# Meta keys moved beside the frame keys, two gate half columns moved into the first attention units, the residual rows loaded by SyncE

## What was changed

Four things. The keys of the meta tokens are copied to columns 0 to 15 of `kT`, ahead of the frame keys, so that one product per head covers both in blocks 0 to 2 (block 3 has one product fewer). The gate half columns 0 and 1 run in units 0 and 1, in PSUM bank 5; each later gate half column is two numbers ahead in its unit, while the output half columns stay. The splits of weight columns 3 to 9, which ran at the end of units 8, 10, ... 20, run at the end of units 7, 9, ... 19. Behind the units one gate half column is left ahead of the output half columns where three were. And x is loaded by SyncE right ahead of the first expert matrices, with one semaphore per tile, where GpSimd loaded it with one for all and the expert matrices waited for it.

```diff
-GATES_FROM = 4
-GATES_IN_UNITS = NU - GATES_FROM
+OUTS_FROM = 4
+OUTS_IN_UNITS = NU - OUTS_FROM
+EARLY_GATES = 2
+
+
+def gate_of_unit(n):
+
+    if n < EARLY_GATES:
+        return n
+    return n - OUTS_FROM + EARLY_GATES if OUTS_FROM <= n <= NU else None
...
         def gate_bank(f):
 
-            return banks(7 if f < GATES_IN_UNITS + 2 or f % 2 == 0 else 3, 0, HALF_TOK)
+            if f < EARLY_GATES:
+                return banks(5, 0, HALF_TOK)
+            return banks(7 if f < OUTS_IN_UNITS + EARLY_GATES or f % 2 == 0 else 3, 0, HALF_TOK)
 
         def out_bank(f):
 
-            return banks(6 if f < GATES_IN_UNITS or f % 2 == 0 else 4, 0, HALF_TOK)
+            return banks(6 if f < OUTS_IN_UNITS or f % 2 == 0 else 4, 0, HALF_TOK)
...
             h_rows = hn_dram.rearrange("(t h) n -> t (h n)", h=2)
             sp.wait_ge(g_made, 2 * COLS)
             sp.wait_ge(p_made, 2 * COLS)
-            sp.wait_ge(h_loaded, 16 * TILES)
+            for t in range(TILES):
+                source = x_prompt[0, t * P:(t + 1) * P, :] if t < FRAME_TILES else x_sample[0]
+                sp.dma_start(h[0:TOK_ROWS[t], t, :], source).then_inc(h_loaded[t], 16)
             load_third("gate", 0)
             load_third("up", 0)
...
-            pool.wait_ge(p_made, 2 * COLS)
-            for t in range(FRAME_TILES):
-                pool.dma_start(h[:, t, :], x_prompt[0, t * P:(t + 1) * P, :]).then_inc(h_loaded, 16)
-            pool.dma_start(h[0:SAMP, FRAME_TILES, :], x_sample[0]).then_inc(h_loaded, 16)
...
                     sigmoids(n)
-                if GATES_FROM <= n <= NU:
-                    gate_out(n - GATES_FROM)
+                if gate_of_unit(n) is not None:
+                    gate_out(gate_of_unit(n))
                 if 1 <= n <= NU:
                     transposed(n - 1)
                 if n < KW:
                     mixed(n)
-                if n == GATES_FROM:
+                if n == OUTS_FROM:
                     columns_high(2)
-                if n >= 8 and n % 2 == 0 and n // 2 - 1 <= 9:
-                    columns_high(n // 2 - 1)
+                if n >= 7 and n % 2 == 1 and n // 2 <= 9:
+                    columns_high(n // 2)
...
-            gate_out(2 * KD + 1)
+            gate_out(OUTS_IN_UNITS + EARLY_GATES + 1)
...
-                if m > KD:
+                if m > KD + 1:
...
-                if f == 0:
+                if f == EARLY_GATES:
                     pe.wait_ge(mix_out, KW)
-                elif f < GATES_IN_UNITS + 3:
+                elif 0 < f < OUTS_IN_UNITS + EARLY_GATES + 1:
                     pe.wait_ge(g_out, f)
-                else:
+                elif f > 0:
                     pe.wait_ge(g_out, f - 1)
...
                 if f == 0:
                     pe.wait_ge(mixed_low, KW)
-                elif f < GATES_IN_UNITS + 1:
+                elif f < OUTS_IN_UNITS + 1:
                     pe.wait_ge(merged, f)
                 else:
                     pe.wait_ge(merged, f - 1)
...
                     if b == FRAME_TILES - 1:
                         if n >= TILES:
                             pe.wait_ge(AT_out, n - FRAME_TILES + 1)
-                        cut = BANK - META
-                        score(starts[0] + BANK, 0, cut, SEQ)
-                        score(starts[0], 0, TOK, ALL)
-                        score(starts[0] + META, 0, 0, cut)
-                        score(starts[1] + META, 1, 0, SEQ)
+                        score(starts[0] + BANK, 0, BANK, META + SEQ)
+                        score(starts[0], 0, 0, BANK)
+                        score(starts[1] + META, 1, META, META + SEQ)
                         at = starts[0] + META + b * P
                         masked(at, 0, P - META)
                         masked(at, P - META, P).then_inc(z_made, 1)
                         masked(starts[1] + META + b * P, 0, P)
                         pe.wait_ge(z_made, Z_BEFORE[n] + 1)
-                        score(starts[1], 1, TOK, ALL).then_inc(z_made, 1)
+                        score(starts[1], 1, 0, META).then_inc(z_made, 1)
                     else:
                         for hh in range(2):
-                            score(starts[hh], hh, TOK, ALL)
-                        for hh in range(2):
-                            score(starts[hh] + META, hh, 0, P * (b + 1))
+                            score(starts[hh], hh, 0, KEYS[b])
...
                     pe.wait_ge(pv_out, n)
+                else:
+                    pe.wait_ge(g_out, EARLY_GATES)
...
-                if GATES_FROM <= n <= NU:
-                    gate_half(n - GATES_FROM)
+                if gate_of_unit(n) is not None:
+                    gate_half(gate_of_unit(n))
                 if n >= 2:
                     values(n - 2)
                 if 1 <= n <= NU:
                     turn(n - 1)
-                if GATES_FROM <= n < NU:
-                    out_half(n - GATES_FROM)
-                elif n == NU:
-                    gate_half(GATES_IN_UNITS + 1)
-
-            for f in (2 * KD + 2, 2 * KD + 3):
-                gate_half(f)
+                if OUTS_FROM <= n < NU:
+                    out_half(n - OUTS_FROM)
+
+            gate_half(OUTS_IN_UNITS + EARLY_GATES + 1)
             for m in range(KD, COLS):
...
-                dve.tensor_copy(kT[:, :, c:c + n],
-                                ps[:, t, :].rearrange("p (j n) -> p j n", j=PAIRS)[:, :, 0:n]).then_inc(kT_out, 1)
+                turned_keys = ps[:, t, :].rearrange("p (j n) -> p j n", j=PAIRS)
+                if t == FRAME_TILES:
+                    dve.tensor_copy(kT[:, :, 0:META], turned_keys[:, :, SAMP:SM])
+                    n = SAMP
+                dve.tensor_copy(kT[:, :, META + c:META + c + n], turned_keys[:, :, 0:n]).then_inc(kT_out, 1)
...
-                if n == GATES_FROM:
+                if n == OUTS_FROM:
                     columns_low(2)
-                if n >= 8 and n % 2 == 0 and n // 2 - 1 <= 9:
-                    columns_low(n // 2 - 1)
-                if GATES_FROM <= n < NU:
-                    branch_half(n - GATES_FROM)
+                if n >= 7 and n % 2 == 1 and n // 2 <= 9:
+                    columns_low(n // 2)
+                if OUTS_FROM <= n < NU:
+                    branch_half(n - OUTS_FROM)
...
-            dve.wait_ge(h_loaded, 16 * TILES)
-
             def take_half(part):
                 j, t = part // TILES, part % TILES
                 n = TOK_ROWS[t]
+                if j == 0:
+                    dve.wait_ge(h_loaded[t], 16)
                 dve.wait_ge(o_made, part + 1)
                 dve.tensor_tensor(h[0:n, t, j * BANK:(j + 1) * BANK], h[0:n, t, j * BANK:(j + 1) * BANK],
```

More of the change, by code:

```diff
@@ L315, in build @@
         pastv_loaded = sem("pastv_loaded")
-        h_loaded = sem("h_loaded")
+        h_loaded = [sem(f"h_loaded{t}") for t in range(TILES)]
         gain_e_loaded = sem("gain_e_loaded")
@@ L1268, in scores @@
                                   skip_group_check=True)
-                        pe.matmul(banks(1, 0, SAMP, SAMP, s * SAMP), q, kT[rows, pair, SEQ:TOK], start=True, stop=False,
+                        pe.matmul(banks(1, 0, SAMP, SAMP, s * SAMP), q, kT[rows, pair, META + SEQ:], start=True, stop=False,
                                   skip_group_check=True)
```

## The computation

```python
def trunk_layer(h, ...):                      # 512 frames behind 16 meta tokens, and 64 sample rows; D_MODEL 1024
    hn = rms_norm(h, norm_mix)
    u, q, k, v, g_pool, g_sb = jnp.split(hn @ w_in, IN_SPLITS, axis=-1)
    q, k = per-head rms_norm of q and k       # 8 heads of 64
    pool_out = multiscale_pool(u, ...)
    sb_out = stick_breaking(q, k, v)          # strictly causal: z = q k^T / 8, sigmoid, reverse cumulative product, @ v
    merged = sigmoid(g_pool) * (pool_out @ w_pool_out) + sigmoid(g_sb) * (sb_out @ w_sb_out)
    h = h + merged @ w_o
    return h + hier_moe(rms_norm(h, norm_ffn), ...)   # 32 experts, 3 matrices of 1024x512 each, top 2 per token
```

## Where the time went without the edit

| what | before |
|---|---|
| time, median of 3 | 960.99 us (960.41 to 965.71) |
| span of the profiled execution (taken by the profiler, beside its own time above) | 959.3 us |
| TensorE busy | 826.4 us (86%) |
| TensorE busy in 200 to 360 us | 160.0 of 160 us |
| DMA share, 450 to 930 us | 1.00 or more in each stretch read |
| expert matrices: first issue; the load that waits for all of `merged @ w_o` | 380.64 us; 445.73 us |

### One profiled run, no edit

One profiled execution on the slowest core, in us unless ns is written; L12 is line 12 of the kernel. 1 busy time (PEld: TensorE's weight loads), 2 busy tenths in 40 slices (PEclk: granted clock), 3 DMA queues, 4 the chain that ended last, 5 costly groups with the idle time before them and its releaser, 6 DMA issues. The chain is left out here.

```text
span 959.3 us, 11008 instructions
## 1 busy us (share of the span) xinstructions
PE 826.4 (86%) x4614; PEld 523.8 (55%) x4614; DVE 271.4 (28%) x530; ACT 213.5 (22%) x396; POOL 127.4 (13%) x140
## 2 busy tenths in 40 slices
PE   5999988999999999996699998878777777786983
PEld 3787875888889998885333333333232323232331
DVE  5654158445454454126210011011010100110100
ACT  4423145444354333124000000000000000000000
POOL 5010024000000001000121222121111111211110
PEclk9999999999999999998799999899999999999998
DMA  9132212121213443575999999999999999999991
GB/s 283 60 139 88 66 33 98 34 68 33 67 33 100 144 132 121 242 289 186 422 408 412 414 413 412 407 415 408 416 411 417 412 419 410 414 409 415 408 401 22
DMA packets 70321, 251.29 MB, mean 262 GB/s; under 512 B 7681, under 2 KB 32305, under 8 KB 45696
## 3 DMA queue, kind: packets, MB, share of 16 engines
q1 hardware_dynamic: 58880, 231.29, 60.4%
q0 software_dynamic: 10352, 19.30, 7.2%
q10 hardware_dynamic: 1040, 0.00, 0.1%
HBM read 242.30 MB, written 15.59 MB: 269 GB/s over the span
## 5 line engine op out<-in xcount | busy, mean ns | idle before, releaser
L1491 PE MATMUL ps<-whole,xT 128*64 128x512 f32 x1024 | 244.4, 632 | 51.2 <-issue 50.3
L1491 PEld LDWEIGHTS ps<-whole,xT 128*64 128x64 f32 x1024 | 89.3, 146 | 203.7 <-issue 203.7
L1928 DVE SCALAR_TENSOR_TENSOR hid<-ps,wgt,silu 128x256 f32<-128x256 f32 x32 | 15.5, 484 | 427.9 <-ACT silu L1057 427.9
L1512 PE MATMUL ps<-whole,hidT 128*64 128x512 f32 x512 | 116.9, 597 | 18.0 <-issue 16.9
L1512 PEld LDWEIGHTS ps<-whole,hidT 128*64 128x64 f32 x512 | 40.2, 136 | 72.7 <-issue 72.0
L1144 PE MATMUL ps<-hn_hi,gate_high 128*128 128x288 f32 x256 | 77.2, 301 | 1.5 <-ACT mixedT L964 1.5
L1144 PE MATMUL ps<-hn_hi,gate_low 128*128 128x288 f32 x256 | 75.7, 296 | 0.0
L1144 PE MATMUL ps<-hn_lo,gate_high 128*128 128x288 f32 x256 | 75.5, 295 | 0.0
L779 POOL DMA_INDIRECT out_y_dram<-yb,idx x32 | 50.5, 1577 | 182.7 <-ACT yb L1061 171.2
L1057 ACT ACTIVATE silu<-ps,wgt 128x256 f32<-128x256 f32 x32 | 15.2, 475 | 260.5 <-PE ps L1491 260.5
L772 POOL DMA_INDIRECT xg<-hn_dram,idx x32 | 33.7, 1052 | 235.7 <-PE ps L1475 208.2
(11 more groups left out here) (265 smaller groups left out, 1140.8 us busy)
## 6 DMA issues: line engine op xcount, KB each, us to landing
whole<-in_w_gate_dram SPq DMA_DIRECT2D x31, 2048.0 KB, 35.0
whole<-in_w_up_dram SPq DMA_DIRECT2D x31, 2048.0 KB, 35.1
whole<-in_w_down_dram SPq DMA_DIRECT2D x31, 2048.0 KB, 35.0
gate_raw<-in_w_in_dram SPq DMA_DIRECT2D x16, 512.0 KB, 4.2
ring<-in_w_in_dram SPq DMA_DIRECT2D x3, 2048.0 KB, 8.5
ring<-in_w_o_dram SPq DMA_DIRECT2D x2, 2048.0 KB, 7.9
xr<-in_x_prompt_dram SPq DMA_DIRECT2D x4, 512.0 KB, 9.6
ring<-in_w_in_dram SPq DMA_DIRECT2D x4, 512.0 KB, 7.6
```

The lines of the kernel that those rows point to most:

```text
L1491: last = pe.matmul(out, xT[:, odd, k % (KD // 2), k // (KD // 2), :], w, start=(k == 0), stop=(k == KD - 1), skip_group_check=True)
L1512: last = pe.matmul(banks(6 + odd, 0, BANK, SLOTS, s * SLOTS), hidT[:, k % (KF // 2), k // (KF // 2), :], w[:, k, s * HALF_D:(s + 1) * HALF ...
```

## Timing with the edit

The kernel needs nearly the same time, 0.47% more.

| what | before | after |
|---|---|---|
| time, median of the 11 runs of each made side by side | 961.42 us | 966.39 us (964.85 to 967.36) |
| ratio, 95% interval | | 1.0047 (1.0033 to 1.0061) |
| span of the profiled execution | 959.3 us | 964.1 us |
| first of the loads that wait for all of `merged @ w_o` | 445.73 us | 452.10 us |

What follows compares the result with a forecast made beforehand. The prediction took TensorE's queue to set the end up to about 445 us. Gates 4.8 + scores 3.3 + x 2.3 - splits 4.4 - hand-over 4.4 = 1.6 us gained, so 959 us, range 953 to 965 us.

Steps and rivals of the forecast that it cites:

- What bounds the kernel: Up to about 445 us TensorE sets the end; what its queue gains by then should reach the end one to one.
- Gates moved: Two gate half columns leave TensorE's full stretch, 6.8 us; the early units grow by 2 us; gain 4.8 us.
- Scores: In the score products on TensorE, 28 products of 16 columns (56 records) go, which saves 3.3 us.
- x: VectorE's wait for the last tile of x goes, with tiles of their own and SyncE's loads: 2.3 us gained.
- Splits: In seven units the next gate half needs the split just made: waits of 0 to 2 us, 4.4 us lost.
- Hand-over behind the units: Behind the units one gate half column, not three, covers the attention output's copies: about 4.4 us of new wait.

## Review

### Why the prediction was wrong: two terms were sized too small, and behind both waits the clock was down

The measured outcome has one main cause: with two gate half columns moved to the front, TensorE waits in the units for weight splits that had a whole unit of slack before (5.8 us in five waits), and behind the units for the copies of the attention output (4.0 us), and behind the longest of the five and behind the 4.0 us it ran at half clock (1.6 us more each). With the moved gates, the splits and the filler put back, and the joined scores and the new loads of x kept, the kernel took 0.9951 of the time of before, against 1.0047 with the whole change. With the moved gates kept and only two orders changed (ScalarE and VectorE split the weights ahead of their copies out of PSUM, the one of AT, the turned attention weights, among them; the copies of the attention output ahead of the gate read behind the units), it took 0.9926.

Point by point, where the prediction had 1.6 us gained and the traces show the end of the front part, the first load of an expert matrix that waits for all of `merged @ w_o`, 6.4 us later (452.10 against 445.73 us):

- **What bounds the kernel, TensorE's queue up to about 445 us with every us passed on to the end: right in the main.** The 6.4 us passed on: each of the experts 0 to 9 began its last products 6.5 us later than before. In the measured medians 5.0 us are left. In the traces the distance leaves 6.3 to 6.7 us only in the last eight experts (4.5 to 8.7 us there, 4.9 us at the end); as one execution of each was traced, why is open.
- **Gates moved, 6.8 us out and 2 us of growth in the early units, 4.8 us gained: right.** The growth is 2.3 us (gate half column of unit 4 at 164.75 against 162.45 us), the two half columns are 6.6 us, so 4.3 us. The prediction did not name one part of what absorbed them: before, TensorE ran at half clock behind its 2.32 us wait in unit 1 (granted clock 0.57 in 144 to 147 us), and with gate work in that place the clock is 1.00 in the same stretch.
- **Scores, 3.3 us: too large.** With the gates put back, the stretch from the gate half column of unit 4 to the start of `merged @ w_o` was 2.4 us shorter than before (205.7 against 208.1 us). What the sum left out is that 7 of the 28 products lie ahead of it, in units 0 to 3, where TensorE waits for ScalarE and VectorE: from the first scores to that gate half column it took 23.96 us with the joined scores and 23.97 us before, so a quarter of the price bought nothing. The other three quarters, 2.5 us, agree with the 2.4 us measured.
- **x, a wait of 2.3 us for its last tile that goes: right.** From the start of `merged @ w_o` to the loads the kernel after takes 73.0 us, before 75.2 us. VectorE now comes to the first addition straight from its split of `w_o`.
- **Splits, 0 to 2 us of wait in each of seven units, 4.4 us in all: the failing step.** The traces show 5.8 us in five waits, up to 2.3 us, and some 0.9 us more in restarts (the first two products behind such a wait start 0.24 us apart, not 0.13 us). The mechanism was as told, a split that ends some 3.8 us behind the turn, longer than TensorE's work up to the next gate; in the row are ScalarE's copy of AT and both splits. The last one is the longest, as no scores lie ahead of the gate half column of unit 20. What was not in the sum at all is the clock: behind that 2.3 us wait 24 products took 4.9 us instead of 3.3 us, so 1.6 us more. In all 8.3 us instead of 4.4 us. With the splits alone moved ahead of the copies, the load came 7.8 us earlier, 7.2 us counted from the first scores, while the half clock behind the units cost 1.2 us more; so the order of the splits was worth 8.4 us.
- **Hand-over behind the units, 4.4 us of wait for the copies of the attention output: the wait right, the term too small.** The wait itself was 4.0 us, and 0.8 us came on for AT ahead of unit 19's values, which a second gate half column had covered (read from the order of the queue; no run put it back alone). Behind it TensorE ran at half clock from 315 to 318 us, 1.6 us more. In all with restarts 6.8 us. With the copies put ahead of the gate read, the load came 4.7 us earlier, 4.4 us counted from the first scores, and a new wait of 1.1 us took part of it: 5.5 us, where the wait and the half clock were 5.6 us.

By the terms: 2.3 (early units) - 6.6 (two half columns) - 2.4 (scores) - 2.2 (x) + 8.3 (splits) + 6.8 (hand-over) = 6.2 us, against 6.4 us measured. Of the 8 us between forecast and trace, 3.9 us are the splits and 2.4 us the hand-over, and 3.2 us of these are the clock alone, which was in the sum at nothing.

The range of 953 to 965 us was too narrow above for that. The trace before showed the danger in two places: behind the 2.32 us wait in unit 1 (0.57 in 144 to 147 us), and in 450 to 470 us, where TensorE waits for the router (0.50 to 0.57). The Trainium skill, "TensorE: Matmul & The Clock Gate", section "HAM oscillation — how this bites in real kernels", says that idle gaps between bursts of matmuls drop the clock to half; by that rule the 4.0 us wait should be priced beyond its length, and the trace agrees (granted clock 0.50 in 315 to 318 us, behind that wait). The gaps that the section describes are longer than 2.3 us, so for the shorter wait the measurement decides: 24 products behind it took 4.9 us instead of 3.3 us.

### What to carry to other kernels

When filler work moves from one stage to another, ask of each stage that it leaves what it was hiding; and when a product comes one step earlier in the order, follow the whole chain of its operand's preparation on the other engines, in queue order, to the last semaphore. If the preparation stands behind something that itself waits for TensorE, put it into the idle time ahead of that: here the same work in another order (both the splits and the output copies) turned 1.0047 into 0.9926. And price a wait on TensorE like these two (2.3 and 4.0 us in a full stretch) by more than its length: here 1.6 us came on top of each, and in another kernel 2.8 us on top of the longer one.

### What the runs showed of the hardware that was not expected

- The clock fell for short waits. A wait of 2.3 us in an otherwise full stretch was followed by about 3.4 us at half clock (products 0.24 us apart instead of 0.13), in both kernels that had this wait, and the 2.32 us wait of unit 1 in the kernel before by a granted clock of 0.57 in 144 to 147 us. Waits of 0.5 to 1.6 us in the units, between full stretches, were followed by none (1.00 in each stretch read behind them).
- The price of the same wait is not fixed. The 4.0 us wait on `sb_lo` was followed by some 3.3 us at half clock in the kernel after and by some 5.9 us in the kernel with the splits moved, and so cost 1.6 us and 2.8 us beyond itself. What decides between the two was not tried.
